# Hybrid gMLP and linear-attention layer: output projections spread among tile five's blocks, second gate buffers, v normalised on VectorE

## The diff under test

- The order of TensorE's blocks changes around tile 4: `output(0)` stands after tile 4's v0 block and gate, `output(1)` after av1, `output(2)` between au0 and au1, `output(3)` between bg0 and bg1, and ag0 of tile 4 comes ahead of its attention. ScalarE, VectorE, GpSimd and the DMA queue follow that order; the homes of tile 4's decays and gate sums move to fit.
- In the state stage, silu of the gate block has two homes (`sgB_`), and u has two in the gMLP half (`uT_`). Attention waits for `po` bank by bank and runs both products of a head together; the transposes of bo come after the next tile's attention. The constant part Q moves ahead of the state stage, and `take_k` of a tile ahead of `take_scores` of the one before.
- The normalised v comes from one VectorE instruction, in place of a shift on VectorE and an activation on ScalarE.
- In the last tile VectorE makes the first half of the last `aoT`, and the transposes of bo stand between the two halves of the A part of the projection.

```diff
-        output(0)
-        spatial(G - 1)
         by_feature("ag0", G - 1)
         by_feature("ag1", G - 1)
+        spatial(G - 1)
         low_rank(G)
-        output(1)
+        by_token("v0", G)
         gate(G)
+        output(0)
 
         for t in range(G, ntiles):
             more = t + 1 < ntiles
-            by_token("v0", t)
+            if t > G:
+                by_token("v0", t)
             by_token("v1", t)
-            if t == G:
-                output(2)
             by_token("av0", t)
             by_token("av1", t)
-            output(t - 1)
+            output(t - 1 if t > G else 1)
             by_feature("q", t)
             by_feature("k", t)
             by_feature("au0", t)
+            if t == G:
+                output(2)
             by_feature("au1", t)
...
             by_token("bg0", t)
+            if t == G:
+                output(3)
             by_token("bg1", t)
+            if t == G:
+                by_feature("ag0", t)
             attend(t)
-            by_feature("ag0", t)
+            if t > G:
+                by_feature("ag0", t)
             by_feature("ag1", t)
...
         for t in range(G):
             by_token("bg0", t)
             by_token("bg1", t)
-            if t in (1, 2):
-                constant_part(t - 1)
+            attend(t)
             if t > 0:
                 transposed_bo(t - 1)
-            attend(t)
...
         def attend(t):
...
+            te.wait_ge(s_Sb, t + 1)
             for h in range(4):
                 hc = slice(h * 256, (h + 1) * 256)
+                if 0 < t < G and h % 2 == 0:
+                    te.wait_ge(s_bo if h else s_bo1, t)
                 te.matmul(po[:, hc], lhsT=scT_[t][:, h, :], rhs=vb_[t][:, hc], start=(h % 2 == 0), stop=False, skip_group_check=True)
-            te.wait_ge(s_Sb, t + 1)
-            for h in range(4):
-                ins = te.matmul(po[:, h * 256:(h + 1) * 256], lhsT=qeT_[t][:, h, :], rhs=Sb[:, h, :], start=False, stop=True, skip_group_check=True)
-            ins.then_inc(s_o, 1)
+                ins = te.matmul(po[:, hc], lhsT=qeT_[t][:, h, :], rhs=Sb[:, h, :], start=False, stop=True, skip_group_check=True)
+                if h % 2 == 1:
+                    ins.then_inc(s_o, 1)
...
             for c0 in (0, 4):
-                te.wait_ge(s_al, c0 // 4 + 1)
+                te.wait_ge(s_al[c0 // 4], 1)
                 for hh in range(2):
                     for fc in range(c0, c0 + 4):
                         te.matmul(py[hh][:, :], ...)
-            transposed_bo(t)
+                if c0 == 0:
+                    transposed_bo(t)
...
-            ve.scalar_tensor_tensor(out=stat[:, 12:13], in0=stat[:, 8:9], scalar=-1.0, in1=stat[:, 11:12], ...).then_inc(s_nmr, 1)
+            ve.tensor_scalar(out=vn[:, :], in0=vg[:, :], scalar1=stat[:, 8:9], scalar2=stat[:, 11:12], op0=ALU.subtract, op1=ALU.mult).then_inc(s_vn, 1)
...
         for t in range(G):
-            if t > 0:
-                take_k(t)
+            if t + 1 < G:
+
+                filled(ve, "sc", t)
+                take_k(t + 1)
             take_scores(t)
...
+        def last_a_half():
+
+            ve.wait_ge(s_u1, ntiles)
+            ve.wait_ge(s_sgT, 2 * ntiles - 1)
+            ve.tensor_tensor(out=aoT_[ntiles - 1][:, 0:4, :], in0=uT[:, 0:4, :], in1=sgT[:, 0:4, :], op=ALU.mult).then_inc(s_al[0], 1)
```

More of the change, by code:

```diff
@@ L59, in list_of_uses @@
     uses += [("q", 0), ("q", 1), ("q", 2), ("q", 3), ("k", 0), ("k", 1), ("kdT", 0), ("sc", 0), ("k", 2), ("v1", 0), ("kdT", 1), ("sc", 1),
-             ("k", 3), ("v1", 1), ("kdT", 2), ("sc", 2), ("v1", 2), ("kdT", 3), ("sc", 3), ("v1", 3)]
+             ("k", 3), ("v1", 1), ("kdT", 2), ("sc", 2), ("v1", 2), ("kdT", 3), ("sc", 3), ("Q", 0), ("Q", 1), ("v1", 3)]
     for t in range(G):
         uses += [("bg0", t), ("bg1", t)]
-        uses += [("Q", t - 1)] if t in (1, 2) else []
+        uses += [("kv0", t), ("kv1", t)]
         uses += [("boT", t - 1)] if t else []
-        uses += [("kv0", t), ("kv1", t)]
     uses += [("av0", 0), ("av1", 0), ("au0", 0), ("boT", G - 1), ("au1", 0)]
     for t in range(1, G):
-        uses += [("av0", t), ("av1", t), ("sp0", t - 1), ("sp1", t - 1), ("ag0", t - 1), ("ag1", t - 1), ("au0", t), ("au1", t)]
-    uses += [("sp0", G - 1), ("sp1", G - 1), ("ag0", G - 1), ("ag1", G - 1), ("lr", G), ("gl", G)]
+        uses += [("av0", t), ("av1", t), ("sp0", t - 1), ("sp1", t - 1), ("au0", t), ("au1", t), ("ag0", t - 1), ("ag1", t - 1)]
+    uses += [("ag0", G - 1), ("ag1", G - 1), ("sp0", G - 1), ("sp1", G - 1), ("lr", G), ("v0", G), ("gl", G)]
     for t in range(G, ntiles):
         more = t + 1 < ntiles
-        uses += [("v0", t), ("v1", t), ("av0", t), ("av1", t)]
+        uses += [("v0", t)] if t > G else []
+        uses += [("v1", t), ("av0", t), ("av1", t)]
         uses += [("q", t), ("k", t), ("au0", t), ("au1", t)]
@@ L75, in list_of_uses @@
         uses += [("sc", t), ("sp0", t), ("sp1", t), ("bg0", t), ("bg1", t)]
+        uses += [("ag0", t)] if t == G else []
         uses += [("kv0", t), ("kv1", t)] if more else []
-        uses += [("ag0", t), ("ag1", t)]
+        uses += [("ag0", t)] if t > G else []
+        uses += [("ag1", t)]
         uses += [("gl", t + 1)] if more else []
@@ L173, in build_nc @@
     odd = lambda t: t < G and t % 2 == 1
-    Eq_ = [heads(t2[:, 0:768] if odd(t) else edk[:, 0:768]) for t in range(ntiles)]
-    Ek_ = [heads(sgB[:, :] if odd(t) else edk[:, 768:1792]) for t in range(ntiles)]
-    dc_ = [heads(usg[:, 0:1280] if odd(t) else edk[:, 1792:3072]) for t in range(ntiles)]
+    Eq_ = [heads(t2[:, 0:768] if odd(t) else edk[:, 1280:2048]) for t in range(ntiles)]
+    Ek_ = [heads(sgB[:, :] if odd(t) or t == G else edk[:, 2048:3072]) for t in range(ntiles)]
+    dc_ = [heads(usg[:, 0:1280] if odd(t) else edk[:, 0:1280]) for t in range(ntiles)]
     groups = lambda a: a.rearrange("p (g t) -> p g t", g=8)
-    boT_ = [groups(half(edk, 512 * t, 1024)) if t < G - 1 else boT[:, :, :] for t in range(ntiles)]
-    aoT_ = [groups(half(edk, 1536 + 512 * t, 1024)) if t < G - 1 else aoT[:, :, :] for t in range(ntiles)]
+    boT_ = [groups(half(edk, 1024 * t, 1024)) if t < G - 1 else boT[:, :, :] for t in range(ntiles)]
+    aoT_ = [groups(half(edk, 1024 * t + 512, 1024)) if t < G - 1 else aoT[:, :, :] for t in range(ntiles)]
+    sgB_ = [usg[:, 1024:2048] if odd(t) else sgB[:, :] for t in range(ntiles)]
     EX_ = [EX[:, min(t, G)] for t in range(ntiles)]
@@ L183, in build_nc @@
     hb_ = [bo if t in (1, 3) else hb for t in range(ntiles)]
+    uT_ = [groups(sgB[:, :]) if odd(t) else uT for t in range(ntiles)]
     vn = bo
-    t1 = t2[:, :].rearrange("p (g t) -> p g t", g=8)
+    t1_ = [groups(edk[:, 2048:3072] if t == G else t2[:, :]) for t in range(ntiles)]
     wTf = xn[:, :].rearrange("p (g t) -> p g t", g=8)
@@ L220, in build_nc @@
     s_vg, s_bns, s_mv, s_lve = sem("v_gelu_halves"), sem("bn_stats"), sem("bn_mv"), sem("ln_var_eps")
-    s_lr, s_nmr, s_vn = sem("ln_rstd"), sem("ln_shift"), sem("vn")
+    s_lr, s_vn = sem("ln_rstd"), sem("vn")
     s_u, s_sgB, s_sgT = sem("u_halves"), sem("sgB_halves"), sem("sgT_halves")
     s_t1, s_u1, s_ao = sem("t1_halves"), sem("u_t1"), sem("aoT")
-    s_o, s_sso, s_mso, s_ro, s_bo, s_boT = sem("o_psum"), sem("sso"), sem("mso"), sem("ro"), sem("bo"), sem("boT")
-    s_al, s_mh, s_yh = sem("aoT_last_halves"), sem("y_last_mean_half"), sem("y_last_halves")
+    s_o, s_sso, s_mso, s_ro, s_bo, s_boT = sem("o_banks"), sem("sso"), sem("mso"), sem("ro"), sem("bo"), sem("boT")
+    s_bo1 = sem("bo_first_half")
+    s_al, s_mh, s_yh = [sem(f"aoT_last_{i}") for i in range(2)], sem("y_last_mean_half"), sem("y_last_halves")
     s_y, s_ssy, s_msy, s_ry, s_yn, s_out = sem("y_psum"), sem("ssy"), sem("msy"), sem("ry"), sem("yn"), sem("out_tile")
@@ L303, in sp_program @@
         load_xn(G + 1)
-        for t in range(2):
-            store(t)
-            load_xr(t + NX)
+        store(0)
+        load_xr(NX)
         for t in range(G, ntiles):
@@ L316, in sp_program @@
             if t == G:
+                store(1)
+                load_xr(3)
+            sy.wait_ge(s_kdT, t + 1)
+            sy.dma_start_transpose(out=kd[:, :].rearrange("p (h d) -> p h d", h=4), in_=flat(kdT)).then_inc(ld_kd, 16)
+            if t == G:
                 store(2)
                 load_xr(4)
-            sy.wait_ge(s_kdT, t + 1)
-            sy.dma_start_transpose(out=kd[:, :].rearrange("p (h d) -> p h d", h=4), in_=flat(kdT)).then_inc(ld_kd, 16)
             store(t - 1)
@@ L520, in pe_program @@
         keys_and_scores(3)
+        constant_part(0)
+        constant_part(1)
         by_token("v1", 3)
@@ L604, in decays_k @@
                 se.wait_ge(s_kdT, t - 1)
+            if t == G + 1:
+                se.wait_ge(s_u1, t)
             se.activation(out=Ek_[t], in_=dc_[t][:, :, 64:320], func=AF.Exp, scale=TAU).then_inc(s_Ek, 1)
@@ L620, in gelu_v @@
                 pt = filled(se, f"av{hh}", t)
```

(206 more changed lines are left out.)

7 lines of the change are left out of this document (2 added, 5 removed).

## What the kernel has to compute

```python
def hybrid_layer(x, ...):                       # x: (8, 2048, 1024) float32
    h = rmsnorm(x, pre_g)
    z = einsum('bsd,de->bse', h, w_in)          # 6160 columns
    a_u, a_v, a_gate, b_q, b_k, b_v, b_gate, b_lr = split(z, ...)
    # A: u * (tril(W_s) @ LN(v) + b_s) in chunks of 128, 8 groups of 128 channels
    a_out = chunked_sgu(gelu(a_u), gelu(a_v), a_ln_g, a_ln_b, a_w_s, a_b_s)
    a_out = a_out * silu(a_gate)
    # B: gated linear attention, 4 heads, dk 128, dv 256, decays from b_lr
    log_a = log_sigmoid(b_lr @ w_a2 + b_a2) / 16
    o = gla_chunked(b_q, b_k, b_v, log_a)
    o = rmsnorm(o per head, b_norm_g)
    b_out = o * silu(b_gate)
    y = einsum('bse,ed->bsd', concatenate([a_out, b_out]), w_out)
    return x + rmsnorm(y, post_g)
```

## The kernel as it stood

| What | Value |
|---|---|
| Time, median of 3 | 540.02 us |
| Profiled execution: its time, span of its slowest core | 540.69 us, 539.6 us |
| Spans of the 8 cores | 536.8 to 539.6 us |
| Granted TensorE clock, mean by core | 0.996 to 0.997 |
| Busy: TensorE, VectorE, ScalarE, GpSimd | 503.7, 284.0, 291.2, 262.0 us |
| v's normalisation on ScalarE (L629), one | 1,241 ns |
| A 128x1024 float32 to bf16 scaling on VectorE (L763, hb) at 166 us, one | 0.75 us |
| `normed_y` on VectorE (L857) at 147.92 us, one | 1.28 us |
| Last matmul of the second projection ends, `normed_y` of it ends | 144.63 us, 149.20 us |
| An ag block and an av block on TensorE in the timeline, half of each pair | 1.9 us, 1.8 us |

### Its profile

How to read it: one execution, slowest core, us unless ns; L and a number is a source line. 1 busy time by engine, 2 the same in 40 slices (tenths; PEclk the granted TensorE clock), 3 DMA queues, 4 the chain that set the end, 5 groups by cost and what they waited for, 6 DMA issues and landing times.

```text
span 539.6 us, 13424 instructions; the slowest of 8 cores (536.8 to 539.6 us)
## 1 busy us (share of the span) xinstructions
PE 503.7 (93%) x5047; PEld 340.7 (63%) x5096; DVE 284.0 (53%) x577; ACT 291.2 (54%) x567; POOL 262.0 (49%) x269
## 2 busy tenths in 40 slices
PE   1998989998889999999999999999999999999983
PEld 1485556885437658476766758576766848576761
DVE  4466475525323647365555637466554747456343
ACT  3674435653425555646575565646565575656541
POOL 5692442433534654536354554536354463635361
PEclk9999999999999999999999999999999999999998
DMA  7999999995224432222232231233232233213021
GB/s 160 208 160 187 171 178 177 172 121 157 79 78 99 129 78 90 31 87 72 70 98 60 90 78 56 55 70 98 70 98 60 90 31 100 60 31 98 1 50 40
DMA packets 43681, 51.78 MB, mean 96 GB/s; under 512 B 32801, under 2 KB 32929, under 8 KB 43618
## 3 DMA queue, kind: packets, MB, share of 16 engines
q1 hardware_dynamic: 38162, 32.27, 22.6%
q0 software_dynamic: 4896, 18.38, 20.2%
q10 hardware_dynamic: 560, 0.27, 0.3%
HBM read 51.73 MB, written 8.39 MB: 111 GB/s over the span
## 4 chain that ended last, share of the span: by engine, by line
PE 76%; DVE 7%; issue 5%; POOL 5%; DMA 4%; ACT 2%; DVEq 0%; POOLq 0%; ACTq 0%; SPq 0%
PE pb L359 26%; PE pb L348 25%; PE po L460 15%; DMA wreg<-x 3%; DMA hT<-hb 1%; PE pb L405 1%; PE po L421 1%; PE po L424 1%; PE pb L435 1%; DVE t L847 1%; POOL usg L1027 1%; DVE bo L813 1%; PE pb L394 1%; DVE t L857 1%; PE pb L476 1%
## 5 line engine op out<-in xcount | busy, mean ns | idle before, releaser
L1027 POOL TENSOR_TENSOR usg<-usg,t 128x1024 f32<-128x1024 f32 x16 | 37.8, 2360 | 55.3 <-DVE t L847 55.3
L359 PE MATMUL pb<-hT,wi_ag 128*128 128x128 bf16 x1024 | 59.9, 219 | 0.2
L359 PE MATMUL pb<-hT,wi_au 128*128 128x128 bf16 x1024 | 59.9, 219 | 0.0
L359 PEld LDWEIGHTS pb<-hT,wi_ag 128*128 128x128 bf16 x1024 | 58.3, 98 | 0.8 <-issue 0.6
L359 PEld LDWEIGHTS pb<-hT,wi_au 128*128 128x128 bf16 x1024 | 57.9, 98 | 0.2
L348 PE MATMUL pb<-wi_v,hT 128*128 128x512 bf16 x240 | 57.2, 388 | 0.8
L348 PE MATMUL pb<-wi_av,hT 128*128 128x512 bf16 x253 | 57.2, 379 | 0.2
L1004 POOL TENSOR_TENSOR edk<-cs 128x256 f32<-128x256 f32 (+1 forms) x48 | 43.9, 946 | 24.4 <-DVE cs L776 24.4
L348 PE MATMUL pb<-wi_bg,hT 128*128 128x512 bf16 x241 | 55.0, 379 | 0.8
L629 ACT ACTIVATE bo<-vg,stat 128x1024 bf16<-128x1024 f32 x16 | 19.9, 1241 | 52.6 <-DVE stat L835 52.6
L847 DVE SCALAR_TENSOR_TENSOR t<-pb,lng,Qsb 128x128 f32<-128x128 f32 x128 | 34.6, 343 | 25.7 <-POOL xr L1041 19.7
(11 more groups left out here) (170 smaller groups left out, 917.9 us busy)
## 6 DMA issues: line engine op xcount, KB each, us to landing
xr<-x SPq DMA_DIRECT2D x16, 512.0 KB, 3.7
out<-xr SPq DMA_DIRECT2D x15, 512.0 KB, 2.6
xn<-x SPq DMA_DIRECT2D x12, 512.0 KB, 3.9
wreg<-w_out POOLq DMA_DIRECT2D x2, 2048.0 KB, 28.7
wi_v<-w_in POOLq DMA_DIRECT2D x2, 1024.0 KB, 20.6
wi_bg<-w_in POOLq DMA_DIRECT2D x2, 1024.0 KB, 38.6
wi_av<-w_in POOLq DMA_DIRECT2D x2, 1024.0 KB, 47.5
wi_au<-w_in POOLq DMA_DIRECT2D x2, 1024.0 KB, 56.7
```

Of the source, the lines that this page charges most:

```text
L359: ins = te.matmul(pt[:, j * 128:(j + 1) * 128], lhsT=wi[what][:, c, j * 128:(j + 1) * 128], rhs=hT[:, c, :], start=(c == 0), stop=(c == 7))
L1027: ge.tensor_tensor(out=uT[:, :, :], in0=uT[:, :, :], in1=t1, op=ALU.mult).then_inc(s_u1, 1)
```

## Measured

Run time stayed within half a per cent, down by 0.35%.

The changed kernel took 538.43 us (median) against 540.06 us for the kernel before on the same chip: a ratio of 0.9965, with a 95% interval of 0.9955 to 0.9976. That is 1.9 us won (540.06 x 0.0035); 8.5 were forecast. The profiled execution took 537.36 us, its slowest core spans 535.8 us.

The account below looks back on a forecast made before the run. TensorE was taken to bound the kernel, leaving only its idle time to win. Gains of 6.2, 1.0, 1.0 and 2.3 us sum to 10.5, less 2 for new waits: 8.5 us won, 531.5 us, range 529.0 to 535.0.

Parts of the forecast that it names:

- That TensorE bounds the kernel and only its idle time can be won: Later tiles: TensorE busy 99.47 of 100 us at full clock; the change removes no matmuls, so only waits can be won.
- The projections spread among tile 4's blocks: Around tile 4: waits of 3.4 us for `normed_y`, 2.0 for v, 1.4 for keys; 6.2 of 6.8 us won.
- the 2 us taken off for the short gap ahead of the attention: Between `output(3)` and tile 4's attention: 3.7 us of blocks against the 4.6 us `po` needs; 2 us given back.
- The last tile: At the end: waits of 1.5 and 1.4 us for the last boT and aoT nearly close; 2.3 us won.
- The state stage: Waits for bo of 2.4 us: `po` bank by bank shortens them, the moved constant part uncovers them; 1.0 us won.
- The wait of 1.0 us for the first tiles' keys: First tiles: this TensorE wait goes with the earlier `take_k`.
- v's normalisation on VectorE: Later tiles: about 0.6 us more ahead of the keys in each of twelve tiles, 542.9 us if spreading won nothing; thought unlikely.
- the one on the constant part: State stage: the moved constant part no longer covers the waits for bo; counted only within the 1.0 us won there.

## Looking back

### Why the gain came to a quarter of the forecast

The main cause is the constant part of the spatial gate (the ones-by-masked-w_s product), which the change moves from the state stage to a place ahead of its operand. The weights w_s are loaded at 33.5 us and land at 51 us; GpSimd needs 4.7 us for two masks; TensorE now comes for the result at 52 to 55 us, where it had come at 64. It waits 1.2 to 3.5 us on every core, and on four of eight cores the granted clock falls to 0.50 behind that wait, which costs another 1.6 to 2.5 us there. With the load of w_s alone issued some 7 us earlier, and every other line of the change kept, the ratio to the kernel before is 0.9824 and not 0.9965. With the constant part alone put back it is 0.9818; with that part alone moved in the kernel before, 1.0049. With matmuls added to fill the wait, no clock falls and it is 0.9921. So the rest of the change was worth 9.8 us, and this one move took back most of it.

The move took 1.4 to 1.5% of the time by those ratios, 7.6 to 7.9 us, more than the stretch from the first k block to the first gMLP block lost: 3.5 us in the median of the cores, and 5.5 between the longest ones (49.6 against 44.1), with the earlier load. The two figures come from different chips, since the changed kernel itself ran on the first only, and the remaining 2 us or more are not explained. That this one move is the main loss is shown; its exact size is not. In the kernel before, the same move alone cost 2.7 us: its waits for v and for `normed_y` near tile 4 came out shorter and made up part of the loss, and in the changed kernel those waits are gone already.

Point by point:

- That TensorE bounds the kernel and only its idle time can be won: right. TensorE is busy for 100 of 100 us in the later tiles, at the full clock.
- The projections spread among tile 4's blocks, with more cover for v and the keys, were forecast at 6.2 us less 2 us for new waits. The stretch from the first gMLP block to tile 5 fell by 6.0 us (103.7 to 97.7), and the new waits in it are 0.9 us on the profile's slowest core (0.4 for `normed_y` ahead of tile 4's attention, 0.5 for a PSUM bank that ScalarE had yet to read); 0.5 us more, for a boT, lies in tile 5 behind it. The spread was right; the 2 us taken off for the short gap ahead of the attention was too much.
- The last tile was forecast at 2.3 us and gave 2.7: its waits of 1.4 and 1.5 us are gone.
- The state stage was forecast to win 1.0 us of its 2.4 us of waits for bo. They rose to 3.0 us. The new order, with the two PSUM banks of the attention taken one by one, does help: with the constant part back as cover the waits are 1.3 us. The lost cover, which I had seen, costs 1.7 us of waits, more than the new order gains.
- The wait of 1.0 us for the first tiles' keys was to go with VectorE's earlier `take_k`: it went, and was lost at once. TensorE came 1 us sooner to the wait for the mask.
- v's normalisation on VectorE was named as the strongest way to a slower kernel (542.9 us): it takes 0.81 us per tile, and the later tiles take 328.2 to 329.3 us by core where they took 328.2 to 329.0. It is not what ate the gain, since both kernels that reached 533.0 us (the one with the constant part put back and the one with the earlier load) have it.

The step that failed is the one on the constant part. I priced its move only by the waits that it had covered, took its own start for granted, and never asked when its operand is ready: a wait of 1.2 to 3.5 us, with a fall of the clock behind it on half of the cores, stood in the sum as nothing. The trace of before had the answer: the mask ended at 55.94 us on core 2, TensorE's last scores ahead of the new place at 54.34, and 1.0 us sooner with the keys' wait gone; that makes a wait of some 2.6 us. The fall of the clock could not be read from any row of before: past the opening, no wait there is longer than 2.0 us, and the clock stays at 1.00 up to the last tile. The range was also too narrow on that side: it held no case in which one part of the change loses. That the rest of the change was worth 9.8 us, near the 8.5 forecast, is in part luck: the stretch of the first tiles' projections gave 6.0 us where 4.2 net were forecast, and the state stage, with its cover back, 0.2 (25.1 to 24.9) where 1.0 was.

### What to carry to other kernels

Before a block is moved earlier on the busiest engine, look up when each of its operands is written in the trace of before, down to the load behind it; the cover that it gave is only one part of the price. On a program whose time is that of the slowest of eight cores, a loss that strikes half of the cores, as the clock's fall did here, can be paid whenever one of them is the slowest: in three of the five executions that count, the slowest core had a mean clock of 0.994 or less. When a large change brings less than its waits promised, time its stretches apart: here two won 6.0 and 2.7 us and one gave back 3.6, and the loss lay in a wait that no row of before showed.

### What the runs showed of the hardware

In the changed kernel the granted clock fell to 0.50 behind an idle stretch of 2.1 us on one core (core 0), and stayed at 1.00 behind one of 3.2 us on another (core 7), in the same execution; with matmuls in the gap it fell on no core. In the kernel before with the constant part alone moved, it fell on core 5 behind two waits of 1.1 us each, close together, and not on core 6 behind waits of 1.0 and 1.5 us. The Trainium skill, page "TensorE: Matmul & The Clock Gate", section "What's actually happening", says that the activity monitor runs freely and is not tied to the kernel's start, so that the moment of a change varies; the four fallen and four unfallen cores agree with that.

In the kernel before, VectorE's shift of one element per partition (L835) took 0.16 us in most tiles and 2.2 us in three tiles of the gMLP half, where it started just behind a GpSimd multiply and ended with it (core 2, start and length):

```profile
127.89 2.33 POOL L1032 TENSOR_TENSOR edk<-usg 128x1024 bf16<-128x1024 f32 x1
128.03 2.22 DVE L835 SCALAR_TENSOR_TENSOR stat<-stat 128x1 f32<-128x1 f32 x1 [1.34 <-POOL stat L1018]
```

The Trainium skill, page "SBUF — State Buffer", section "SBUF: two separate sides", states an exclusive lock between a GpSimd operation that reads SBUF and a VectorE operation with two inputs in SBUF, held for the whole instruction; these two rows agree. The change's one-instruction form (L881) took 0.81 us in all sixteen tiles. How much of the 2.0 us that TensorE waited for v in that tile came from this was not tried by itself.
